# Weight blocks of tile 1 read from DRAM as contiguous rows instead of column slices

## The diff under test

Each block is copied into an array of its own ahead of the launch, `piece0` to `piece15`, with 128 rows: row p holds, for k = 0 to 7, the block's columns of weight row 128 k + p. This is the order in which the buffer of a partition is read. The load of a block is now 128 contiguous rows of 7,040 or 8,192 bytes, instead of 1,024 slices of 880 or 1,024 bytes. The view of the buffer that TensorE reads, the order of the blocks and every wait are the same.

```diff
-def weight_pieces(A):
-
-    w2 = A["w_in_2"][0].rearrange("(k p) n -> p k n", p=P)
-    ...
-    out = [w2[:, :, 512:732], w2[:, :, 732:952]]
-    for c in (952, 1464, 0, 1976):
-        out += [w2[:, :, c:c + 256], w2[:, :, c + 256:c + 512]]
-    for w in (wo, wq):
-        out += [w[:, :, c:c + 256] for c in range(0, D, 256)]
+PIECE_FROM = [("w_in_2", 512, 220), ("w_in_2", 732, 220)]
+PIECE_FROM += [("w_in_2", c + h, 256) for c in (952, 1464, 0, 1976) for h in (0, 256)]
+PIECE_FROM += [(w, c, 256) for w in ("w_out_2", "w_peer_q_2") for c in range(0, D, 256)]
+
+def piece_rows(inputs):
+    out = []
+    for w, c, n in PIECE_FROM:
+        block = inputs[w][0][:, c:c + n].reshape(KT, P, n)
+        out.append(np.ascontiguousarray(block.transpose(1, 0, 2).reshape(P, KT * n)))
     return out
...
-        pieces = weight_pieces(A)
+        pieces = [A[f"piece{j}"] for j in range(len(PIECE_FROM))]
...
+        def piece_land(j):
+            return piece[j % 2][:, 0:KT * PIECE_FROM[j][2]]
...
             for j in range(2, len(pieces)):
                 signal, count = PIECE_DONE[j - 2]
                 sp.wait_ge(s[signal], count)
-                sp.dma_start(piece_at(j), pieces[j]).then_inc(p_in[j % 2], 16)
+                sp.dma_start(piece_land(j), pieces[j]).then_inc(p_in[j % 2], 16)
```

More of the change, by code:

```diff
@@ L259, in weight_blocks @@
     return out
-def weight_pieces(A):
-    w2 = A["w_in_2"][0].rearrange("(k p) n -> p k n", p=P)
-    wo = A["w_out_2"][0].rearrange("(k p) n -> p k n", p=P)
-    wq = A["w_peer_q_2"][0].rearrange("(k p) n -> p k n", p=P)
-    out = [w2[:, :, 512:732], w2[:, :, 732:952]]
-    for c in (952, 1464, 0, 1976):
-        out += [w2[:, :, c:c + 256], w2[:, :, c + 256:c + 512]]
-    for w in (wo, wq):
-        out += [w[:, :, c:c + 256] for c in range(0, D, 256)]
+PIECE_FROM = [("w_in_2", 512, 220), ("w_in_2", 732, 220)]
[6 more added lines that the diff above has]
+        out.append(np.ascontiguousarray(block.transpose(1, 0, 2).reshape(P, KT * n)))
     return out
@@ L429, in piece_at @@
         def piece_at(j):
-            n = pieces[j].shape[2]
+            n = PIECE_FROM[j][2]
             return piece[j % 2][:, 0:KT * n].rearrange("p (k n) -> p k n", k=KT)
+        def piece_land(j):
+            return piece[j % 2][:, 0:KT * PIECE_FROM[j][2]]
         def filled(name):
@@ L2408 @@
     args["peer_uv"] = nc.dram_tensor("peer_uv", both.shape, mybir.dt.from_np(both.dtype), kind="ExternalInput").ap()
+    for j, rows in enumerate(piece_rows(inputs)):
+        arrays[f"piece{j}"] = rows
+        args[f"piece{j}"] = nc.dram_tensor(f"piece{j}", rows.shape, mybir.dt.from_np(rows.dtype), kind="ExternalInput").ap()
     arrays["consts"] = constant_table()
```

## The program it belongs to

```python
def second_block(x, c, positions, w_ada, ...):
    ...
    h = rms_norm(x, g_mix[l]) * (1.0 + scale1) + shift1
    proj = h @ w_in[l]                       # 1024 x 2496
    q_a, lat, k_r, iq, ik, iw, q_b, k_b, v_b, f_b = jnp.split(proj, split_at, axis=-1)
    o_a = dsa_attention(...)
    o_b = forgetting_attention(...)
    mixed = jnp.concatenate([rms_norm(o_a, g_out_a[l]), rms_norm(o_b, g_out_b[l])], axis=-1)
    x = x + gate1 * (mixed @ w_out[l])       # 1024 x 1024
    h2 = rms_norm(x, g_ffn[l]) * (1.0 + scale2) + shift2
    x = x + gate2 * peer_ffn(h2, w_peer_q[l], ...)
    return rms_norm(x, g_final)

def peer_ffn(h, w_q, keys1, keys2, u, v):
    ...
    q = (hc @ w_q)                           # 1024 x 1024, then 8 heads choose 16 experts each
    act = gelu(einsum('cd,chkd->chk', hc, u[expert]))
    return einsum('chk,chkd->cd', g * act, v[expert])
```

## Baseline

| | before |
|---|---|
| median of three runs | 1520.28 us (1515.04 to 1520.29) |
| the profiled execution's own time | 1517.05 us |
| its span in the profile | 1515.2 us |
| TensorE matmul busy | 1354.8 us (89%) |
| VectorE busy | 900.8 us (59%) |
| DMA over the span | 424.53 MB, mean 280 GB/s |
| GpSimd's queue (gathers above all) | 36896 packets, 268.48 MB, 43.4% of the 16 engines' span |
| SyncE's queue (weights above all) | 98352 packets, 155.09 MB, 29.0% |
| share of DMA in the chain that ended last | 23% |

### Profiler output for the unedited kernel

One profiled execution on the slowest core, in us unless ns is written; L12 is line 12 of the kernel. 1 busy time (PEld: TensorE's weight loads), 2 busy tenths in 40 slices (PEclk: granted clock), 3 DMA queues, 4 the chain that ended last, 5 costly groups with the idle time before them and its releaser, 6 DMA issues.

```text
span 1515.2 us, 14880 instructions
## 1 busy us (share of the span) xinstructions
PE 1354.8 (89%) x5314; PEld 874.0 (58%) x5314; DVE 900.8 (59%) x2253; ACT 292.5 (19%) x691; POOL 293.9 (19%) x289
## 2 busy tenths in 40 slices
PE   7999999999999999999968889988599877777776
PEld 6887888898677777757564454444354222222222
DVE  3458452136137777333266846778468878877765
ACT  2023101140010000133332113542121112111101
POOL 0002001110100000000012322334125433333330
PEclk9999999999999999999988988999899999999999
DMA  8343634303369888266368989999999999999995
GB/s 287 113 167 112 222 112 159 119 1 111 126 222 331 293 296 300 84 209 249 112 236 327 421 311 363 340 350 422 411 371 406 424 425 425 426 425 425 425 425 224
DMA packets 135322, 424.53 MB, mean 280 GB/s; under 512 B 10642, under 2 KB 53064, under 8 KB 102352
## 3 DMA queue, kind: packets, MB, share of 16 engines
q0 software_dynamic: 36896, 268.48, 43.4%
q1 hardware_dynamic: 98352, 155.09, 29.0%
HBM read 422.48 MB, written 1.06 MB: 280 GB/s over the span
## 4 chain that ended last, share of the span: by engine, by line
PE 64%; DMA 23%; DVE 5%; ACT 4%; issue 3%; SPq 0%; DVEq 0%; POOL 0%; POOLq 0%; ACTq 0%
PE psum L556 29%; DMA wr<-peer_uv,arena 12%; PE psum L1023 11%; DMA arena<-peer_uv,arena 6%; PE psum L807 4%; PE psum L783 2%; DMA arena<-in_w_out 2%; DMA arena<-in_w_in 2%; PE psum L877 2%; PE psum L994 2%; DMA xc<-peer_uv,arena 2%; PE psum L861 1%; PE psum L853 1%; PE psum L945 1%; PE psum L604 1%
## 5 line engine op out<-in xcount | busy, mean ns | idle before, releaser
L556 PE MATMUL psum<-hT,wr 128*128 128x256 f32 x1792 | 393.0, 381 | 1.6 <-DVE hT L1579 1.6
L1023 PE MATMUL psum<-wr,arena 128*128 128x512 f32 x644 | 316.1, 622 | 69.8 <-DVE arena L2191 69.5
L556 PEld LDWEIGHTS psum<-hT,wr 128*128 128x128 f32 x1792 | 342.1, 191 | 51.6 <-issue 5.3
L1023 PEld LDWEIGHTS psum<-wr,arena 128*128 128x128 f32 x644 | 115.4, 195 | 249.6 <-issue 249.1
L2392 POOL DMA_INDIRECT wr<-peer_uv,arena x161 | 152.4, 947 | 442.4 <-PE psum L1023 309.2
L2222 DVE CUSTOM_DVE_ANT_0 wr<-psum,wr 128x1024 f32<-128x1024 f32 x161 | 196.2, 1218 | 50.4 <-DMA wr<-peer_uv,arena 49.8
L1023 PE MATMUL psum<-arena 128*128 128x512 f32 x276 | 133.6, 609 | 29.5 <-DVE arena L2191 29.3
L2191 DVE TENSOR_SCALAR arena<-cst,arena 128x128 f32<-128x128 f32 x256 | 89.4, 349 | 67.9 <-ACT arena L1427 67.0
L1427 ACT ACTIVATE arena<-arena 128x1 f32<-128x1 f32 x256 | 49.8, 202 | 401.1 <-DVE arena L2222 396.6
L1023 PEld LDWEIGHTS psum<-arena 128*128 128x128 f32 x276 | 47.2, 189 | 112.9 <-issue 112.7
L2222 DVE CUSTOM_DVE_ANT_0 arena<-psum,arena 128x1024 f32<-128x1024 f32 x69 | 84.3, 1222 | 29.2 <-DMA arena<-peer_uv,arena 29.0
(11 more groups left out here) (321 smaller groups left out, 1441.4 us busy)
## 6 DMA issues: line engine op xcount, KB each, us to landing
wr<-in_w_in SPq DMA_DIRECT2D x22, 2048.0 KB, 8.4
arena<-in_w_ada SPq DMA_DIRECT2D x12, 2048.0 KB, 9.7
wr<-in_w_up SPq DMA_DIRECT2D x22, 1024.0 KB, 7.9
wr<-in_w_down SPq DMA_DIRECT2D x5, 2048.0 KB, 9.3
arena<-in_w_in SPq DMA_DIRECT2D x8, 1024.0 KB
wr<-in_w_a_out SPq DMA_DIRECT2D x2, 2048.0 KB, 8.2
wr<-in_w_b_out SPq DMA_DIRECT2D x2, 2048.0 KB, 8.5
wr<-in_w_o SPq DMA_DIRECT2D x2, 2048.0 KB, 7.8
```

Of the source, the lines that this page charges most:

```text
L556: mm = nc.tensor.matmul(bank[p % 4][:, f * S:(f + 1) * S], slot(i)[:, k, c:c + P], act[:, k, :], start=k == 0, stop=k == KT - 1)
L1023: mm = nc.tensor.matmul(bank[(6, 0)[t] + half][:, :], diag[:, n % DIAGS, :], gring[slot_of][:, D + half * BANK:D + (half + 1) * BANK], sta ...
```

## Measured

Faster: a run takes 1.6% less time than it did.

The changed kernel took 1496.22 us (median of four runs, 1494.91 to 1497.28) beside 1520.28 us before: ratio 0.9842, interval 0.9809 to 0.9875, 24 us less. The profiled execution took 1497.28 us, its span was 1495.5 us, 19.7 us shorter than the one before. One correction to the count of blocks above: the list has 18 entries, two of 220 columns and sixteen of 256, so the arrays run to `piece17`.

The account below looks back on a forecast made before the run. Bounds: gathers on nearly full DMA queues after 1165 us, and before that also TensorE's waits for weight blocks. Savings of 9.4, 0 and 5.1 us sum to 14.5 of 1520.3 us: 1506 us, 8 in 10 between 1494 and 1517 us.

Parts of the forecast that it names:

- 8 KB rows end the waits: Weight blocks beside gathers, 851 and 1054 us: taking turns row by row, long rows end TensorE's idle 9.4 and 11.6 us.
- the estimate of 5 to 8 us: Landing time forecast for a 1 MB weight block in 8 KB rows, if it takes turns with the gathers.
- 9.4 us for the first stand: Around 851 us: queues move only 359 GB/s, so gathers can move up with TensorE; whole 9.4 us counted.
- None of the 11.6 us: Around 1054 us: queues already move 416 GB/s, so releasing TensorE only makes it wait for gathers sooner; nothing counted.
- 5.1 us for the 84 us: From 1081 to 1165 us, four blocks pass at 389 GB/s; long pieces at 414 GB/s save 5.1 us.
- The rival: Long-row blocks take an equal share from gathers; 9.4 us return as gather waits, 1518 us; chance 0.23 of within 0.5%.

## Afterwards

### Why the prediction was right in its direction and low in its size

**The main cause.** TensorE no longer stands for weight blocks that land late (a stand: it is idle until a block lands). Before, it stood 9.41 us for a block of the attention queries and 11.19 us for one of the output projection, and both stands reached the end, the second in part. With all blocks in long rows but the first of these issued late, so that TensorE stood 9.39 us, the span was 12.1 us longer than the changed kernel's. With only the output projection's blocks in slices of 1 KB TensorE stood 10.73 us, and the span was 11.0 us longer, though TensorE had been 5.5 us late ahead of that stand already, most of it by a lower granted clock. With short rows for the first fourteen blocks, and TensorE multiplying something at hand in place of the last eight of them and so waiting for none of these, the traced span was 1495.4 us beside the changed kernel's 1495.5 us; the four executions of that kernel took 1497 to 1505 us.

**That a block of 1,024 rows of 1 KB lands late because it takes turns with the gathers, and that 8 KB rows end the waits: right.** A block took 8.9 us to land in the changed kernel, and 21.8 to 28.8 us in slices beside full queues (medians in three runs). The counts show the turns; the profile's packets are single rows here. While TensorE stood for the output projection, 1054 to 1069 us, the gathers' queue (q0) and the blocks' queue (q1) of the kernel before moved about as many of them each (packets, MB, share of the engines' time):

```profile
q0 software_dynamic: 768, 5.58, 88.0%
q1 hardware_dynamic: 764, 0.78, 14.6%
```

In the changed kernel, while a block landed between 871 and 879 us:

```profile
q0 software_dynamic: 328, 2.33, 70.0%
q1 hardware_dynamic: 141, 1.05, 31.3%
```

One short row for about each gather row, then, gives the blocks 0.78 of 6.36 MB; long rows get 1.05 of 3.38 MB. That is under a third and not the half that turns row by row would give them, and the estimate of 5 to 8 us was somewhat short; why the turns are not even there is open. TensorE waited for no block. The place in memory has no part in it: contiguous blocks moved in rows of 1 KB took 1522.04 us, the time of before. The Trainium skill, "DMA: Bandwidth & Descriptors", section "Queues, rings and completion order", says that an engine goes round the queues that have work and takes a whole packet of several descriptors from one before it turns to the next; the counts and the landing times agree with turns, and no run here shows how many rows a turn holds.

**9.4 us for the first stand, its idle time alone: the mechanism was right, the term too small.** It was worth 12.1 us, by the run with one block issued late. Of the 2.7 us more, 2.6 are the restart: the first 16 matmuls took 6.25 us in that run and 6.18 in the kernel before, instead of 3.62 us.

**None of the 11.6 us for which TensorE waited for blocks around 1054 us, because the queues were full there at 416 GB/s: wrong, and the main miss.** A full queue during a stand was taken as proof that the stand is free. It was only filling the slots that TensorE would empty later. Up to about 1145 us TensorE and the engines around it paced the work, not the queues: the chain of waits before ran through TensorE, VectorE and ScalarE from 900 to 1053 us and from 1081 to 1165 us, with no wait for a gather. Three of its pieces (start us, us, what):

```profile
1095.78 5.60 PE psum L1023 x12
...
1143.73 10.50 PE psum L1023 x24
...
1165.79 18.99 DMA arena<-peer_uv,arena
```

So most of the time TensorE stood was lost: of the 19.7 us between the traces the first stand alone is 12.1, which leaves some 8 us for the second. The queues showed it only afterwards, when the slots were full. With the output projection alone in slices they moved 419 to 425 GB/s up to 1081 us and 364 GB/s for the 64 us that followed.

**5.1 us for the 84 us from 1081 us on, which ran at 389 GB/s, put down to short rows: the term was there, its cause was not.** That low rate was mostly the stand's own after-effect: with the output projection alone in slices, 364 GB/s came from 1081 to 1145 us, where only long rows pass. Short rows that TensorE did not stand for ran at 417 to 419 GB/s, against 421 to 423. So this term stood in, by luck, for a part of the second stand, which had been counted as nothing. The Trainium skill, "DMA: Bandwidth & Descriptors", section "Specifications", gives 512 bytes as the smallest transfer at line rate; rows of 1,024 bytes lost about 1% here, which agrees with it to within that.

**The sum.** 14.5 us were forecast, 9.4 and 5.1; the two traces are 19.7 us apart. TensorE's lead grew to 10.2 us at the first stand, 12.8 just after it, 14.5 by the output projection, 25.8 at the second stand and 27.2 at most; 24.0 were left when the last expert query began, as two groups of matmuls met a lower clock in the changed kernel, and 19.8 at the end, since it comes up against the landing of the gathers at 1144 us, earlier in its work than before. The forecast range, 1494 to 1517 us, held the time, at its lower end. The rival, that long rows would crowd the gathers out and bring the 9.4 us back as gather waits, did not come true: some 4 of the 24.0 us came back as waits for gathers, and 20 stayed.

**What stays open.** The medians are 24 us apart and the traces 20. The kernel before spread over 10 us from run to run, the one with contiguous short rows over 7.6 us, the changed kernel over 2.4 us, and no trace of a longer execution of any of them was taken. One place where executions can part lies ahead of the change: in the traces with only the output projection's or only the expert queries' blocks in slices TensorE lost 5.5 and 3.5 us before the first slice, most of it in matmuls at a lower clock between 735 and 785 us. Whether the longer executions lost their time there is not shown.

### What to carry to other kernels

Ask of a stand whether the engine that stands paces the work around it, and read that from the chain of waits, not from the rate of the queues during the stand: a ring that is being filled moves bytes at the full rate, and the loss shows only once it is full (here 364 GB/s in the 64 us behind a stand through which the queues had moved 419). A load that must land soon beside a saturating stream needs few, long rows; here 1 MB took 8.9 us in 128 rows and 21.8 to 28.8 us in 1,024, at nearly the same total rate. When one late load is mended, look at the next of its kind: the expert queries' slices, which had come in time, were late once the earlier stands were gone.

### What the runs showed of the hardware

What two queues on the same engines moved went by the count of rows more than by bytes: in 15 us, 768 packets of 5.58 MB in one and 764 of 0.78 MB in the other. So 1 MB in 1,024 rows landed in 21.8 to 28.8 us and in 128 rows in 8.9, while the total rate hardly changed (417 to 419 GB/s against 421 to 423).

The same slices landed in time in one kernel and late in another: with the queues at 419 to 422 GB/s the four expert query blocks took 28.8 us to land (median), and TensorE stood 14.3 us for them (3.62 and 10.67), where it had not stood in the kernel before, with the queues at 385 GB/s.

TensorE's granted clock fell after the stand, and this was dearer than expected. In the kernel before it was 0.73 from 867 to 878 us, of which TensorE was busy 1.59 us, and 0.82 from 878 to 890 us, all of it busy, so part of these 12 us ran at 1.2 GHz and the rest at 2.4 GHz; in the changed kernel, which was busy throughout, it was 1.00 in both. The price was 2.6 us on 16 matmuls (6.18 against 3.62 us), over a quarter of the stand itself.

The clock also differed between kernels at the same instructions, behind the same wait. Behind 1.23 us of idle time, at 737 us or so, the granted clock from 735 to 745 us was 1.00 in the changed kernel and 0.58 and 0.68 in the two with only the output projection's or the expert queries' blocks in slices; the same 16 matmuls took 7.13, 9.57 and 9.35 us. No run here shows why.
